# An encoder block on eight cores: half of the SiLU units moved behind attention, gates in two phases, and another order and split of the last products

## The edit

Three things are changed.

1. In the first `last_stage` the gates run in two phases: first `ga` and `wao` for all eight chunks of both groups, then `gb` and `wco`. The product of phase one is kept in 4096-element buffers (`part`) that lie over the values of attention. The weights of `wab` are loaded in two halves (`wa`, `wc`). The SiLU units 4 to 7 (`zt`, `zy`) leave attention and stand between the first chunks of phase one; they use a buffer of their own (`tz[1]`).
2. At the end the chunks of w_down are ordered a6, a7, b6, b7 and not a6, b6, a7, b7; the norm sums of group 2 are put into b6 and all its eight `fx` ahead of `d b7`.
3. The last norm's scale is also written to PSUM, one instruction earlier than to SBUF, and VectorE reads it there for five of the last eight products. For chunks 1, 3 and 5 ScalarE multiplies by the gain, GpSimd by the scale, and ScalarE issues their stores.

```diff
+SIDE = (1, 3, 5)
@@ plan
+    def gates_apart(a, b):
+        for c in range(8):
+            late(("ga", a, c), [("ga", 0, c), ("wa", 0, c)])
+            late(("wao", a, c))
+            if c < 4:
+                t.order.append(("zt", 4 + c))
+            late(("ga", b, c))
+            late(("wao", b, c))
+            if c < 4:
+                t.order.append(("zy", 4 + c))
+        for c in range(8):
+            late(("gb", a, c), [("gb", 0, c), ("wc", 0, c)])
+            late(("wco", a, c))
+            late(("gb", b, c))
+            late(("wco", b, c))
@@ last_stage
+        if h == 0:
+            gates_apart(a, b)
-        for c in range(8):
+        for c in range(8 if h else 0):
...
-        for c in range(8):
+        for c in range(6 if h else 8):
             late(("d", a, c), [("d", h, c, i) for i in range(3)])
-            if h and c == 7:
-                late(("st2", a))
-                mark("fx", a, 0, 2)
             late(("d", b, c))
+        if h:
+            late(("d", a, 6), [("d", h, 6, i) for i in range(3)])
+            late(("d", a, 7), [("d", h, 7, i) for i in range(3)])
+            late(("st2", a))
+            late(("d", b, 6))
+            mark("fx", a, 0, 8)
+            late(("d", b, 7))
@@ attention's list
-        for kind, n in (("zn", 3), ("zt", 8), ("zy", 10)):
-            at.setdefault(n + (13 * j if j < 6 else 187 + 15 * (j - 6)), []).append((kind, j))
+        for kind, n in (("zn", 3), ("zt", 8), ("zy", 10))[0:3 if j < 4 else 1]:
+            at.setdefault(n + 13 * j, []).append((kind, j))
...
-    mark("fx", NG - 2, 2, 6)
     late(("st2", NG - 1))
-    mark("fx", NG - 1, 0, 8)
+    for c in range(8):
+        if c not in SIDE:
+            mark("fx", NG - 1, c, 1)
@@ gpsimd, at its end
+            e.wait_ge(s[need_rs[0]], need_rs[1])
+            for n, c in enumerate(SIDE):
+                e.wait_ge(s["xg"], n + 1)
+                e.tensor_tensor(out=x1[:, c, GT:2 * GT], in0=x1[:, c, GT:2 * GT], in1=rs[1], op=ALU.mult).then_inc(s["fy"], 1)
@@ tensor
+                        if label == ("d", NG - 1, 6) and k == 10:
+                            sums(("st2", NG - 2), 0, 8)
                         if label == ("d", NG - 1, 7) and k == 10:
-                            sums(("st2", NG - 2), 0, 8)
                             sums(("st2", NG - 1), 0, 7)
@@ scalar
+                if label == ("st2", NG - 1):
+                    e.activation(out=bank(b), in_=out, func=AF.Exp, scale=-0.5).then_inc(s["rsp"], 1)
+                    e.wait_ge(s["rsp"], 1)
                 e.activation(out=out, in_=out, func=AF.Exp, scale=-0.5).then_inc(s["rs"], 1)
...
+                    if g >= 4:
+                        e.wait_ge(s["pv"], 64 * NG)
+                    e.activation(out=tz[g // 4], in_=zc[:, 2 * g:2 * g + 2, :], func=AF.Tanh).then_inc(s["zt"], 1)
...
+                    if kind == "d" and g == NG - 1 and label[2] in SIDE:
+                        e.wait_ge(s["sq"], SQ[label][1])
+                        e.activation(out=chunk, in_=chunk, func=AF.Identity, scale=vecs[:, V_GFIN + label[2]:V_GFIN + label[2] + 1]).then_inc(s["xg"], 1)
+            for n, c in enumerate(SIDE):
+                e.wait_ge(s["fy"], n + 1)
+                e.dma_start(out=out_d[c, :, gcol(NG - 1)], in_=x1[:, c, GT:2 * GT]).then_inc(s["oe"], 16)
@@ vector
-                                           in1=rs[g % 2], op0=ALU.mult, op1=ALU.mult).then_inc(s["fx"], 1)
+                                           in1=rs[g % 2] if g < NG - 1 else bank(T.bank[("st2", g)][0]), op0=ALU.mult, op1=ALU.mult).then_inc(s["fx"], 1)
```

More of the change, by code:

```diff
@@ L353, in late @@
         if last and kind == "wco":
-            t.ends("lw", fills[("wab", h, c)], t.full(label))
+            t.ends("lw", fills[("wab" if h else "wc", h, c)], t.full(label))
+        if last and kind == "wao" and h == 0:
+            t.ends("lw", fills[("wa", h, c)], t.full(label))
+        if kind == "wao" and h == 0:
+            t.ends("p", fills[("ga", "t")], t.free(label))
         if last and kind == "d":
@@ L362, in late @@
             t.mt[label] = event
-            t.ends("p", fills[("ga", "t")], event)
+            if h:
+                t.ends("p", fills[("ga", "t")], event)
             t.ends("p", fills[("gb", "t")], event)
@@ L372, in late_tile @@
         if n < NTP:
-            freed = ("zsl", 8) if n < 2 else ("ao", NH * NG) if n == 2 else t.free(("qh", NG - 1, NH - 1))
+            freed = ("zsl", 4) if n < 2 else ("ao", NH * NG) if n == 2 else t.free(("qh", NG - 1, NH - 1))
             t.tile[("p", label)] = (n, freed)
@@ L558, in build_nc @@
     tt = [tta[:, i * GT:(i + 1) * GT] for i in range(NT)]
-    tz = tta[:, 0:2 * GT].rearrange("p (k n) -> p k n", k=2)
+    KVf = KV.bitcast(F32)
+    part = [KVf[:, i * 4096:(i + 1) * 4096].rearrange("p (c n) -> p c n", c=8) for i in range(2)]
+    tz = [tta[:, 0:2 * GT].rearrange("p (k n) -> p k n", k=2), KVf[:, 8192:9216].rearrange("p (k n) -> p k n", k=2)]
     rec = tt[2]
@@ L601, in build_nc @@
                 "dg", "cst", "cvr", "zsub", "zmul", "zm", "zt", "zsl", "zsd", "m2", "hv",
-                "S", "exp", "pv", "rc", "ao", "tg", "mt", "wdm", "fx"])
+                "S", "exp", "pv", "rc", "ao", "tg", "mt", "wdm", "fx", "fy", "xg", "rsp", "oe"])
     with contextlib.ExitStack() as stack:
@@ L685, in _ @@
                     for c in range(8):
-                        e.wait_ge(s["fx"], 16 * h + 8 * i + c + 1)
+                        if h and i and c in SIDE:
+                            continue
+                        e.wait_ge(s["fx"], 24 + c + 1 - sum(x < c for x in SIDE) if h and i else 16 * h + 8 * i + c + 1)
                         e.dma_start(out=out_d[c, :, gcol(2 * h + i)], in_=x1[:, c, i * GT:(i + 1) * GT]).then_inc(s["od%d" % c], 16)
             for c in range(8):
-                e.wait_ge(s["od%d" % c], 16 * NG)
+                e.wait_ge(s["od%d" % c], 16 * (NG - 1 if c in SIDE else NG))
+            e.wait_ge(s["oe"], 16 * len(SIDE))
         @block.gpsimd
@@ L727, in _ @@
                     load(label, wab_d[c])
+                elif kind in ("wa", "wc"):
+                    load(label, wab_d[c, :, 0:4, :] if kind == "wa" else wab_d[c, :, 4:8, :])
                 elif kind == "wo":
@@ L734, in _ @@
                     load(label, wd_d[c, :, 8 * i:min(NFF, 8 * i + 8), :])
+            need_rs = NORM[("st2", NG - 1)][0]
+            e.wait_ge(s[need_rs[0]], need_rs[1])
+            for n, c in enumerate(SIDE):
+                e.wait_ge(s["xg"], n + 1)
+                e.tensor_tensor(out=x1[:, c, GT:2 * GT], in0=x1[:, c, GT:2 * GT], in1=rs[1], op=ALU.mult).then_inc(s["fy"], 1)
         @block.tensor
@@ L941, in _ @@
                         e.wait_ge(s["ao"], 8 * g + 8)
-                    lin(label, weight(("wab", g // 2, label[2])), [aoT[:, g, i, :] for i in range(4)])
+                    lin(label, weight(("wab" if g >= 2 else "wa", g // 2, label[2])), [aoT[:, g, i, :] for i in range(4)])
                 elif kind == "wco":
@@ L945, in _ @@
                         e.wait_ge(s["zsd"], 64 * 16)
-                    w = wr[T.slot[("wab", g // 2, label[2])][0]]
-                    lin(label, w[:, 4:8, :], [zs[:, i, gcol(g)] for i in range(4)])
+                    if g >= 2:
+                        w = wr[T.slot[("wab", 1, label[2])][0]][:, 4:8, :]
+                    else:
+                        w = weight(("wc", 0, label[2]))
+                    lin(label, w, [zs[:, i, gcol(g)] for i in range(4)])
                 elif kind == "wo":
@@ L1076, in _ @@
                         e.wait_ge(s["zsl"], g)
-                    e.activation(out=tz, in_=zc[:, 2 * g:2 * g + 2, :], func=AF.Tanh).then_inc(s["zt"], 1)
+                    if g >= 4:
+                        e.wait_ge(s["pv"], 64 * NG)
+                    e.activation(out=tz[g // 4], in_=zc[:, 2 * g:2 * g + 2, :], func=AF.Tanh).then_inc(s["zt"], 1)
                 elif kind in ("st1", "st2"):
@@ L1092, in _ @@
                     held = actT if kind == "wo" else m2T
-                    e.activation(out=held[:, label[2], hcol(g)], in_=x1[:, label[2], hcol(g)], func=AF.Square).then_inc(s["sq"], 1)
+                    chunk = x1[:, label[2], hcol(g)]
+                    e.activation(out=held[:, label[2], hcol(g)], in_=chunk, func=AF.Square).then_inc(s["sq"], 1)
+                    if kind == "d" and g == NG - 1 and label[2] in SIDE:
[4 more added lines that the diff above has]
+                e.dma_start(out=out_d[c, :, gcol(NG - 1)], in_=x1[:, c, GT:2 * GT]).then_inc(s["oe"], 16)
         @block.vector
@@ L1287, in _ @@
                     e.wait_ge(s["zt"], g + 1)
-                    e.scalar_tensor_tensor(out=zsP[:, 2 * g:2 * g + 2, 0:512], in0=tz, scalar=1.0, in1=zc[:, 2 * g:2 * g + 2, :],
+                    e.scalar_tensor_tensor(out=zsP[:, 2 * g:2 * g + 2, 0:512], in0=tz[g // 4], scalar=1.0, in1=zc[:, 2 * g:2 * g + 2, :],
```

(15 more changed lines are left out.)

## The program it belongs to

```python
h = rms_norm(x, g_mix) * (1 + scale_m) + shift_m
q_a, kv_a, k_rope, conv_in, gate_logits = split(h @ w_in)
y_a = mla_attention(...) @ w_attn_o            # 8 heads, full softmax over 2048 keys
z = depthwise_conv(glu(conv_in))
z = silu(layer_norm(z))                        # the SiLU units
y_b = z @ w_conv_out
merged = sigmoid(g_a) * y_a + sigmoid(g_b) * y_b
x = x + gate_m * (merged @ w_out)
h2 = rms_norm(x, g_ffn) * (1 + scale_f) + shift_f
x = x + gate_f * ((silu(h2 @ w_gate) * (h2 @ w_up)) @ w_down)
return rms_norm(x, g_final)
```

## Where the time went without the edit

| | |
|---|---|
| time, median of 3 runs | 1207.76 us (1207.62 to 1208.07) |
| profiled execution, its own time | 1208.06 us |
| its span, slowest core | 1206.5 us (8 cores: 1203.7 to 1206.5) |
| TensorE busy | 1109.0 us, 92% |
| ScalarE busy | 541.6 us, 45% |
| VectorE busy | 583.8 us, 48% |
| GpSimd busy | 169.4 us, 14% |
| granted TensorE clock, mean | 0.986 of full speed |
| chain that ended last | PE 83%, ACT 6%, DMA 4%, issue 3%, DVE 3% |

### One profiled run, no edit

How to read it: one execution, slowest core, us unless ns; L and a number is a source line. 1 busy time by engine, 2 the same in 40 slices (tenths; PEclk the granted TensorE clock), 3 DMA queues, 4 the chain that set the end, 5 groups by cost and what they waited for, 6 DMA issues and landing times.

```text
span 1206.5 us, 17351 instructions; the slowest of 8 cores (1203.7 to 1206.5 us)
## 1 busy us (share of the span) xinstructions
PE 1109.0 (92%) x5205; PEld 480.0 (40%) x5308; DVE 583.8 (48%) x726; ACT 541.6 (45%) x709; POOL 169.4 (14%) x320
## 2 busy tenths in 40 slices
PE   1497899889999999999989999999999989999995
PEld 0243344333443333444434444444444434444442
DVE  4617764698556765444543443112734443443114
ACT  1546375899999999222631111113222721111111
POOL 1116410000110000211111111111111111111100
PEclk9998999999999999999989999999999989999998
DMA  9886130001433236845535555455993545545514
GB/s 170 159 178 132 26 61 9 10 18 27 70 52 65 36 69 159 126 76 79 70 44 89 78 72 76 69 76 95 204 214 56 70 70 80 79 72 75 75 26 139
DMA packets 68165, 100.98 MB, mean 84 GB/s; under 512 B 20848, under 2 KB 26480, under 8 KB 68080
## 3 DMA queue, kind: packets, MB, share of 16 engines
q0 software_dynamic: 39872, 68.99, 38.1%
q1 hardware_dynamic: 28208, 30.88, 9.7%
HBM read 153.21 MB, written 8.39 MB: 134 GB/s over the span
## 4 chain that ended last, share of the span: by engine, by line
PE 83%; ACT 6%; DMA 4%; issue 3%; DVE 3%; SPq 0%; DVEq 0%; ACTq 0%; POOL 0%; POOLq 0%
PE psb L963 24%; PE psb L763 20%; PE psb L975 12%; PE psb L891 9%; PE psb L909 7%; PE psb L826 5%; DMA KV<-w_ada_c 3%; PE psb L870 3%; ACT U L1067 2%; PE psb L920 1%; ACT xha L1067 1%; PE psb L796 1%; DMA U<-x_t 1%; DVE U L1343 1%; ACT U L1084 1%
## 5 line engine op out<-in xcount | busy, mean ns | idle before, releaser
L1067 ACT ACTIVATE U<-psb 128x1024 bf16<-128x1024 f32 x171 | 169.7, 1021 | 9.7 <-PE psb L891 9.3
L891 PE MATMUL psb<-U,KV 128*128 128x512 bf16 x500 | 149.0, 377 | 11.9 <-ACT U L1067 6.1
L963 PE MATMUL psb<-U,KV 128*128 128x512 bf16 x659 | 149.6, 383 | 6.0 <-ACT U L1084 5.2
L1004 ACT ACTIVATE tt<-psb 128x512 f32<-128x512 f32 x93 | 55.5, 597 | 213.4 <-PE psb L963 117.1
L1309 DVE RECIPROCAL tt<-psb 64x512 f32<-64x512 f32 x32 | 107.4, 3355 | 72.6 <-PE psb L909 72.4
L963 PE MATMUL psb<-U,wr 128*128 128x512 bf16 x503 | 115.7, 385 | 5.8 <-ACT U L1084 5.2
L1330 DVE SCALAR_TENSOR_TENSOR U<-psb,small,U 128x512 f32<-128x512 f32 x64 | 48.0, 750 | 150.4 <-PE psb L975 123.9
L963 PEld LDWEIGHTS psb<-U,KV 128*128 128x128 bf16 x672 | 66.1, 98 | 87.7 <-issue 10.4
L909 PE MATMUL psb<-U,KV 128*128 128x512 bf16 x333 | 99.6, 378 | 0.9 <-ACT U L1067 0.4
L1067 ACT ACTIVATE xha<-psb 128x1024 bf16<-128x1024 f32 x85 | 86.8, 1021 | 3.8 <-PE psb L891 3.5
L1093 ACT ACTIVATE U<-U 128x512 bf16<-128x512 f32 x32 | 20.1, 629 | 135.1 <-DVE U L1330 135.1
(11 more groups left out here) (173 smaller groups left out, 1412.1 us busy)
## 6 DMA issues: line engine op xcount, KB each, us to landing
KV<-w_gu_c POOLq DMA_DIRECT2D x42, 256.0 KB, 4.9
U<-x_t SPq DMA_DIRECT2D x32, 256.0 KB, 6.7
wr<-w_ada_c POOLq DMA_DIRECT2D x32, 256.0 KB, 6.1
U<-x_t SPq DMA_DIRECT2D x16, 512.0 KB, 13.9
wr<-w_gu_c POOLq DMA_DIRECT2D x32, 256.0 KB, 4.6
out<-U SPq DMA_DIRECT2D x32, 256.0 KB, 4.5
KV<-w_ada_c POOLq DMA_DIRECT2D x4, 1024.0 KB, 30.9
KV<-w_gate_c POOLq DMA_DIRECT2D x16, 256.0 KB, 5.6
```

The source lines that it names most:

```text
L891: m = e.matmul(bank(2 * (N % 2) + i), kT[:, hd, kt * 128:(kt + 1) * 128], qT[:, hd, :], start=True, stop=True)
L963: m = e.matmul(bank(b), w[:, k, :], m2T[:, k, hcol(g)], start=(k == 0), stop=(k == 7))
L1004: e.activation(out=tiles[i], in_=bank(T.bank[label][0]), func=AF.Tanh, scale=0.5).then_inc(s[sem], 1)
L1067: e.activation(out=pT[N % NPT], in_=PSB[N % 2][:, :], func=AF.Exp, scale=ATTN_SCALE).then_inc(s["exp"], 1)
```

## Measured

Change in run time: -0.38%.

| | before | after |
|---|---|---|
| time, median | 1207.91 us (1207.62 to 1209.95, 4 runs) | 1203.54 us (1202.66 to 1204.39, 4 runs) |
| ratio, 95% interval | | 0.9962 (0.9949 to 0.9975) |
| profiled execution: its time, its span | 1208.06, 1206.5 us | 1203.84, 1202.3 us |
| spans of the 8 cores | 1203.7 to 1206.5 us | 1197.3 to 1202.3 us |
| granted TensorE clock of the cores | 0.985 to 0.986 | 0.985 to 0.987 |

The kernel is 4.4 us faster by the medians, 0.4%, which is small but outside the interval of the noise.

The account below looks back on a forecast made before the run. The prediction took ScalarE to bound attention, and the last products and their stores to bound the end. Its sum was 1207.8 - 3.2 (attention) - 2.3 (end) = 1202.3 us, range 1199.6 to 1205.6.

Parts of the forecast that it names:

- Attention: In attention: ScalarE sets the pace, four moved SiLU tanh free about 0.95 us each, 3.8 us, counted as 3.2 us.
- TensorE's fillers: In attention: qh and mods bring TensorE close to its limit, so 3.2 us is counted instead of 3.8 us.
- The gates: First last_stage: the new gate order has the same matmuls; moved units through the shuffle about 15 us before they are read.
- The feared way to the other side: Gates: load of x beside gate weights starves TensorE by 8 us or more, 1210 us; held unlikely, chance of slower 0.05.
- The end: After the last sum: VectorE's five products end about 1199.1, GpSimd's three near 1200, stores some 4 us; gain 2.3 us.
- The step that failed: At the end: products done near 1200 plus some 4 us for the stores give 1203.5 to 1204.3 us.
- The prediction's remark: At the end: 16 stores carried 290 to 400 GB/s, so eight still need about 6 us, which gives 1204 us.
- the sum: Whole kernel: 1207.8 less 3.2 in attention and 2.3 at the end gives 1202.3 us.

## Afterwards

### Why the prediction was right, and by which sizes

**What made the kernel faster.** There are two gains of about the same size. Four tanh of 1.05 us on ScalarE left attention, which shortened it by 3.0 us (from 270.3 to 267.3). And the products of group 2 were taken from between the last sum matmul (the last matmul of the kernel, for the last group's norm) and the last group's products, which shortened what follows that matmul from 13.4 us to 10.9. About 1 us was given back between the two, to a lower TensorE clock on part of the cores. The forecast was 1202.3 us (1199.6 to 1205.6); measured were 1203.54 us, a ratio of 0.9962. The forecast gain was 5.5 us, the measured one 4.4, and 3.65 on a second chip.

**Attention: right, with its mechanism.** The prediction said that ScalarE sets the pace, that each tanh frees about 0.95 us and that TensorE's fillers would eat some of it: 3.2 us. Measured were 3.0 us on the cores at full clock: 0.75 us for each of the first two units and about 0.9 for the other two. With the changed kernel and four tanh of the same size put back into attention, their results unused, attention took 270.3 us again, though VectorE's products and the shuffle had moved. So ScalarE's time is enough to explain the whole of it.

**The gates: right.** From the first gate matmul to the first matmul of the feed-forward network it took 112.23 us before and after, on every core. The feared way to the other side was that the load of x starves TensorE, since it now waits for the moved units and runs beside the gate weights. The load was issued at 509.9 us instead of 447.8, the DMA engines were at a share of 0.99, and TensorE was busy for 30.00 of 30 us. The moved units were through the shuffle 10 us before they were read (5.6 on one core) and not 15, which cost nothing.

**The end: the size right, the mechanism half wrong.** Predicted were 2.3 us, measured 2.4, and that they agree is partly luck. The prediction said: group 2's products are out of the way, VectorE does five of the last eight and GpSimd three, these end 2 us earlier than before, and some 4 us of stores follow. The products did end 1.85 us earlier (6.55 us behind the last sum matmul instead of 8.40), and 4.4 us of stores followed. But the split between the engines is worth nothing. With all eight products on VectorE, the scale in SBUF alone and everything else of the change kept, the products ended 0.9 us later, the kernel ended 10.6 us behind the last sum matmul against 10.9 to 11.0, and the time was the same (ratio to before 0.9967 against 0.9962 and, on a second chip, 0.9968). With the order of before and no split, the end took 13.2 us. So the order alone makes the gain. The step that failed took an earlier end of the products for an earlier end of the kernel.

What sets the end is the stores. On the slowest core of the version without the split they went at 382 GB/s, which is one chunk of 256 KB each 0.69 us, and VectorE makes one chunk each 0.67 us: it alone keeps them full. The prediction's remark that eight stores need about 6 us whatever the products do was the right bound, and it should have been applied to the version without the split. (Its own figures also leave a little slack: from 1206.5 us to the 1204 it arrives at are 2.5 us and not 2.3.) Before, six of group 2's products ended at 1196.7 us, 1.2 us after the scale of the last group was ready, and the stores of both groups shared the last 15 us; now most of group 2's stores have landed when the last sum matmul comes. The means of the cores divide the order's gain into 1.0 us for VectorE's earlier start and 1.8 us for the shorter wait for the stores. The new order is three things in one (the order of the chunks, the place of group 2's sum, its eight products ahead of the last chunk), and they were not run apart.

GpSimd's products took 1.25 to 1.27 us each, 3.72 us for three, within the 1.1 to 1.5 that were assumed. The Trainium skill, GPSIMD Engine Reference, section 3.1 Elementwise, gives about 2.6 cycles per element for such a two-input operation, which makes an estimate of 1.1 us for 512 elements at the 1.2 GHz it names. The measured 1.26 us is 14% above it.

**What was not in the sum: the clock.** The two gains are 5.4 us where the clock does not interfere, and more than the 4.4 that were timed. Between the first matmul of the first feed-forward network and the last sum matmul, the same work took 599.3 us in the mean before and 600.6 after; on four of eight cores it took 601.6 to 601.7. On those the granted clock fell to the lower level (1.2 GHz) for part of 590 to 600 us, right after TensorE's waits of 0.3 to 0.9 us for the first normalised chunks. The other cores passed this place at the upper level (2.4 GHz). All cores, before and after, fall between 608 and 624 us and between 963 and 979 us, during or right after a wait of 2.4 us, so those falls are no part of the difference. With the first part of the change alone, attention was 3.0 us shorter at full clock, but the stretch behind it took 1.0 us more in the mean; over all executions the mean span of the cores moved by 2.0 us.

The Trainium skill, TensorE: Matmul & The Clock Gate, Part 1, says that the window in which activity is judged runs free of the kernel, so that the point of a change differs from run to run. That the same instructions meet the low clock on one core and not on the next agrees with it.

Does the shorter attention cause this early fall near 590 us? The counts of the 56 profiled cores speak for it. On 18 of them, before and after, the clock is also low for a stretch inside attention, near 240 us, ahead of the first tanh that was moved; the early fall came on none of these. Of the others, it came on 11 of 19 with attention at 267.3 us, and on 1 of 19 with attention at 270.3 us; of these 19, the five with the whole change and four idle tanh put back differ from the changed kernel in attention alone. The place of the next fall leans the same way. On cores without the early fall it comes 21.6 to 22.2 us behind the first feed-forward matmul with the long attention (18 cores), and only at 21.6 to 21.75 with the short one (8 cores), as if the shorter attention had moved all cores towards an edge behind which the fall comes early. This last is a reading of the traces. What stays open is the proof: no kernel was run that changes only the moment at which the waits come.

### What to carry to other kernels

When two engines look full in a stretch, the one whose instructions follow each other without a gap is the one to relieve. The gain of each moved instruction is at most its distance to the next one (0.95 us here) and not its duration (1.05); measured were 0.75 to 0.9. A kernel with the same instruction put back unused shows that it was this engine. At the end of a kernel, first compare the rate at which the last results are made with the rate at which they can be stored: if one engine already makes them as fast as the stores go, splitting the work brings nothing, while finishing the other groups' results and stores before the last one is ready did here. Compare kernels of eight cores by stretch and core, since the time is that of the slowest core, and a gain of 3 us in one stretch can be partly hidden by the clock in another.

### What the runs showed of the hardware

- The granted clock makes kinds of cores in one execution: the same stretch behind the first gates took 599.0, 599.7 or 601.7 us in the changed kernel, and attention 267.3 or 268.8 us, with hardly any value between, although every core ran the same instructions. A core with the low stretch in attention never had the early one in the feed-forward network (18 and 12 of 56 cores).
- The rate of the last stores differs from core to core. Between 4 and 8 us behind the last sum matmul it was 303 to 382 GB/s, 363 in the mean, with all stores on one queue and each issued as its chunk was ready, and 304 to 380, 354 in the mean, with three of them on ScalarE's queue. So the second queue is not what makes it low on some cores; what does is not known. With the stores of two groups together (the kernel before) the same stretch had 247 to 332 GB/s, 297 in the mean, at a share of the DMA engines of 1.05 to 1.08.
- Five products on VectorE with the scale read from PSUM took 3.38 us, 0.68 each, as against 0.67 with the scale in SBUF. Reading it from PSUM cost nothing that can be seen here.
